# Two out-projection chunks started between the steps of the last attention head

**Trace summary.** How to read it: one execution, slowest core, us unless ns; L and a number is a source line. 1 busy time by engine, 2 the same in 40 slices (tenths; PEclk the granted TensorE clock), 3 DMA queues, 4 the chain that set the end, 5 groups by cost and what they waited for, 6 DMA issues and landing times.

```text
span 1578.8 us, 20926 instructions
## 1 busy us (share of the span) xinstructions
PE 1173.8 (74%) x8440; PEld 759.5 (48%) x8440; DVE 626.3 (40%) x1110; ACT 150.0 (10%) x354; POOL 111.4 (7%) x143
## 2 busy tenths in 40 slices
PE   2298899999997998876757757757757757756755
PEld 2187788888885887523313213313323313313311
DVE  6476766665884101445313213213213213213213
ACT  3000312122212101020000000000000000000001
POOL 4232111111111000000000000000000000000000
PEclk9598999999998999897988887878888888888888
DMA  9997999989995634799999999999999999999995
GB/s 312 348 349 254 346 372 366 366 304 308 373 373 197 249 124 177 286 423 426 397 423 425 423 424 425 423 423 427 422 424 426 423 423 426 423 423 426 423 423 232
DMA packets 142584, 577.75 MB, mean 366 GB/s; under 512 B 10318, under 2 KB 75980, under 8 KB 101068
## 3 DMA queue, kind: packets, MB, share of 16 engines
q1 hardware_dynamic: 115644, 474.37, 75.5%
q0 software_dynamic: 26896, 102.77, 18.1%
HBM read 575.02 MB, written 2.10 MB: 366 GB/s over the span
## 4 chain that ended last, share of the span: by engine, by line
PE 50%; DMA 39%; DVE 6%; another core or an unknown queue 2%; ACT 1%; issue 1%; SPq 0%; DVEq 0%; ACTq 0%
DMA ring<-in_moe_w_gu_dram 23%; DMA ring<-in_moe_w_d_dram 11%; PE psum L522 11%; PE psum L703 7%; PE psum L637 7%; PE psum L532 5%; PE psum L679 5%; PE psum L732 4%; DMA ring<-in_da_w_in_dram 4%; PE psum L752 4%; DVE arena L973 2%; PE psum L563 2%; PE psum L503 1%; PE psum L455 1%
## 5 line engine op out<-in xcount | busy, mean ns | idle before, releaser
L703 PE MATMUL psum<-ring,ada_ring 128*32 128x256 f32 x4000 | 299.5, 450 | 172.1 <-DMA ring<-in_moe_w_gu_dram 172.1
L703 PEld LDWEIGHTS psum<-ring,ada_ring 128*32 128x32 f32 x4000 | 134.7, 121 | 331.1 <-DMA ring<-in_moe_w_gu_dram 223.8
L973 DVE SCALAR_TENSOR_TENSOR arena<-ada_ring,silu_c,arena 128x512 f32<-128x512 f32 x360 | 270.6, 752 | 27.8 <-DMA ada_ring<-in_ada_w_dram 16.3
L732 PE MATMUL psum<-ring,arena 128*32 128x512 f32 x1024 | 170.3, 811 | 32.1 <-ACT arena L900 16.6
L522 PE MATMUL psum<-region_b,ring 128*128 128x256 f32 x768 | 167.8, 379 | 0.0
L522 PEld LDWEIGHTS psum<-region_b,ring 128*128 128x128 f32 x768 | 145.0, 190 | 19.2
L1280 DVE TENSOR_TENSOR arena<-psum,arena 32x512 f32<-32x512 f32 x112 | 76.9, 687 | 194.7 <-PE psum L732 192.0
L1269 DVE TENSOR_SCALAR arena<-arena 128x128 f32<-128x128 f32 x32 | 7.3, 227 | 356.4 <-ACT arena L895 356.4
L400 POOL DMA_DIRECT2D ada_ring<-in_ada_w_dram x128 | 98.0, 768 | 369.9 <-DVE arena L973 362.6
L637 PE MATMUL psum<-ring,region_a 128*128 128x256 f32 x512 | 114.9, 386 | 0.9 <-ACT region_a L820 0.9
L732 PEld LDWEIGHTS psum<-ring,arena 128*32 128x32 f32 x1024 | 38.6, 135 | 140.4 <-issue 87.8
(11 more groups left out here) (200 smaller groups left out, 717.9 us busy)
## 6 DMA issues: line engine op xcount, KB each, us to landing
ring<-in_moe_w_gu_dram SPq DMA_DIRECT2D x125, 2048.0 KB, 26.0
ring<-in_moe_w_d_dram SPq DMA_DIRECT2D x64, 2048.0 KB, 25.6
ada_ring<-in_ada_w_dram POOLq DMA_DIRECT2D x64, 1024.0 KB, 9.8
ring<-in_da_w_in_dram SPq DMA_DIRECT2D x24, 2048.0 KB, 27.7
ada_ring<-in_ada_w_dram POOLq DMA_DIRECT2D x64, 512.0 KB, 9.7
ring<-in_da_w_out_dram SPq DMA_DIRECT2D x8, 2048.0 KB, 26.6
region_a<-in_x_dram SPq DMA_DIRECT2D x1, 2048.0 KB, 13.3
region_b<-in_x_dram POOLq DMA_DIRECT2D x1, 2048.0 KB, 8.1
```

What stands on the lines that cost most here:

```text
L703: last = mm(psum[32 * n:32 * n + 32, B_GU, 0:256].rearrange("p (a b) -> p a b", a=2), x_items[:, k, SLOTS * i:SLOTS * (i + 1)], w[:, :, n ...
L732: last = mm(psum[32 * n:32 * n + 32, B_D + i % 2, :], hid_t[:, k, :], w[:, kk, n, :], start=k == 0, stop=k == FT - 1)
L973: ins = v.scalar_tensor_tensor(out=acc[:, par, :], in0=w, scalar=silu_c[:, k:k + 1], in1=acc[:, par, :], op0=ALU.mult, op1=ALU.add)
```

**Starting point.**

- median of 3 runs: 1578.09 us (1577.83 to 1581.13)
- the profiled execution: its own time, span: 1580.5 us, 1578.8 us
- TensorE matmul, weight load: 1173.8 us (74%), 759.5 us (48%)
- VectorE, ScalarE, GpSimd: 626.3, 150.0, 111.4 us
- DMA: 577.75 MB, 366 GB/s over the span
- chain that ended last: PE 50%, DMA 39%, DVE 6%
- out-projection matmuls (L637): 512, 114.9 us busy

**Reference program.**

```python
mod = (cond @ ada_w + ada_b)                      # shifts, scales and gates, from c
sh1, sc1, g1, sh2, sc2, g2 = jnp.split(mod, 6)
hm = rms_norm(x, norm1_g) * (1.0 + sc1) + sh1
q, k, v = jnp.split(hm @ w_in, 3)                 # per head: two q, two k of 128, one v of 256
s = q @ k.T
p = softmax(s - slope * dist)
o = rms_norm((p[0] - lam * p[1]) @ v, subln_g) * (1.0 - lam_init)
x = x + g1 * (concat_heads(o) @ w_out)            # the out-projection
hf = rms_norm(x, norm2_g) * (1.0 + sc2) + sh2
x = x + g2 * hierarchical_moe(hf, ...)            # 32 experts, all weights read
return rms_norm(x, final_g)
```

**Change tried.** The first fourteen contraction steps of chunk 0 and of chunk 1 (those of heads 0 to 6) are done in pieces between the three steps of the last head, and the last two of both behind it. The gate is then spread behind chunk 1's end, and the loop goes on with chunk 2. Since one accumulation of a bank is now open over other work, only its first matmul starts the bank. The chunks and the gate's spreads lie in other PSUM banks (B_Q to B_MOD are banks 0, 1, 2, 3, 5, 6, 7).

```diff
@@ -166,6 +166,8 @@
         EARLY_STEP = (0, 0, 1, 2, 3, 4)
         EARLY_BANK = (B_Q, B_K, B_S + 1, B_V, B_AT, B_O)
         B_LOGIT = 2
+        OUT_BANK = (B_Q, B_K, B_AT, B_O, B_S, B_S + 1, B_AT, B_O)
+        GATE1_BANK = (B_V, B_S, B_S + 1, B_MOD)
         B_G, B_GU, B_HT, B_D = 0, 4, 5, 6
 
         C_G, N1_G, F_G, SUB_G, LAM = 0, 16, 32, 48, 50
@@ -598,11 +600,35 @@
                 mm(psum[:, b, :], ones[:], diag[:, 4 * n:4 * n + 4, :].rearrange("p a b -> p (a b)"),
                    start=True, stop=True).then_inc(gate_spread, 1)
 
+            def out_part(ch, k0, k1):
+                n = QKV_CH + ch
+                for a in range(TT):
+                    for k in range(k0, k1):
+                        last = mm(psum[:, OUT_BANK[ch], VD * a:VD * (a + 1)], attn_t[:, k, P * a:P * (a + 1)],
+                                  slot16(n % RING)[:, k, :], start=k == 0 and a == 0, stop=k == KT - 1,
+                                  skip_group_check=True)
+                if k1 == KT:
+                    last.then_inc(w_used, 1)
+
+            def out_loaded(ch):
+                n = QKV_CH + ch
+                pe.wait_ge(w_loaded[n % RING], 16 * (n // RING + 1))
+
+
+            done_k = 2 * (HEADS - 1)
+            pe.wait_ge(ot_copied, done_k - 2)
+            out_loaded(0)
+            out_part(0, 0, done_k - 2)
             transpose_probs(last_head)
+            out_part(0, done_k - 2, done_k)
             attend(last_head, 1)
+            out_loaded(1)
+            out_part(1, 0, 6)
             transpose_out(last_head)
-
+            out_part(1, 6, done_k)
             pe.wait_ge(ot_copied, 2 * HEADS)
+            out_part(0, done_k, KT)
+            out_part(1, done_k, KT)
 
             def transpose_x1(ch):
                 pe.wait_ge(x1_ready, ch + 1)
@@ -627,35 +653,28 @@
                                   stop=ch == OUT_CH - 1 and k == 1, skip_group_check=True)
                 last.then_inc(logits_added, 1)
 
-            for ch in range(OUT_CH):
-                n = QKV_CH + ch
-                pe.wait_ge(w_loaded[n % RING], 16 * (n // RING + 1))
-                if ch >= 4:
+            pe.wait_ge(diag_ready, 1)
+            pe.wait_ge(qkv_ready, QKV_CH)
+            sum_mod(23, 1)
+            for i, b in enumerate(GATE1_BANK):
+                if b == B_MOD:
+                    pe.wait_ge(mod_ready, 24)
+                spread_diag(i, b)
+            for ch in range(2, OUT_CH):
+                out_loaded(ch)
+                if ch >= 6:
                     pe.wait_ge(y_read, ch - 3)
-                for a in range(TT):
-                    for k in range(KT):
-                        last = mm(psum[:, 3 + ch % 4, VD * a:VD * (a + 1)], attn_t[:, k, P * a:P * (a + 1)],
-                                  slot16(n % RING)[:, k, :], start=k == 0, stop=k == KT - 1)
-                last.then_inc(w_used, 1)
-                if ch == 0:
-                    pe.wait_ge(diag_ready, 1)
-                    pe.wait_ge(qkv_ready, QKV_CH)
-                    sum_mod(23, 1)
-                    for i, b in enumerate((B_Q, B_K, B_V, B_MOD)):
-                        if b == B_MOD:
-                            pe.wait_ge(mod_ready, 24)
-                        spread_diag(i, b)
-                if ch == 1:
+                out_part(ch, 0, KT)
+                if ch == 2:
                     pe.wait_ge(gate_ready, 4)
                     pe.wait_ge(router_loaded, 96)
                     for k in range(KT):
                         last = mm(psum[:, B_MOD, 0:36], mod[:, SH2 + k:SH2 + k + 1].to_broadcast([P, P]),
                                   router_w[:, k, :], start=k == 0, stop=k == KT - 1)
                     last.then_inc(bias_spread, 1)
-                if ch >= 1:
-                    transpose_x1(ch - 1)
-                if ch >= 2:
-                    add_logits(ch - 2)
+                    transpose_x1(0)
+                transpose_x1(ch - 1)
+                add_logits(ch - 2)
             add_logits(OUT_CH - 2)
             transpose_x1(OUT_CH - 1)
             add_logits(OUT_CH - 1)
@@ -857,7 +876,7 @@
             copy_probs(HEADS - 1)
             norm_out(HEADS - 1)
             copy_out(HEADS - 1)
-            for n, b in enumerate((B_Q, B_K, B_V, B_MOD)):
+            for n, b in enumerate(GATE1_BANK):
                 keep_gate1(n, b)
             for ch in range(OUT_CH):
 
@@ -1102,7 +1121,7 @@
                 dve.wait_ge(w_used, QKV_CH + ch + 1)
                 if ch:
                     dve.wait_ge(x1_ready, ch)
-                v.tensor_tensor(y_tmp, psum[:, 3 + ch % 4, :].rearrange("p (a n) -> p a n", a=TT),
+                v.tensor_tensor(y_tmp, psum[:, OUT_BANK[ch], :].rearrange("p (a n) -> p a n", a=TT),
                                 gate1[:, cols].unsqueeze(1).to_broadcast([P, TT, VD]), ALU.mult).then_inc(y_read, 1)
                 dve.wait_ge(y_read, ch + 1)
                 v.tensor_tensor(x_res[:, :, cols], x_res[:, :, cols], y_tmp, ALU.add).then_inc(x1_ready, 1)
```

**Predicted.** TensorE was taken to set the pace until the experts' weights take over. Idle time 9.60 us, chunk 2.63 and attend 1.81 made 14.0, plus an estimated 1.5, 15.5 won; predicted 1562.6 us, between 1560.5 and 1566.0.

**Effect.** The edit saved 0.9% of the run time.

| | before | changed |
|---|---|---|
| median, 4 runs each | 1579.21 us (1577.83 to 1581.13) | 1565.37 us (1563.44 to 1566.41) |
| ratio | | 0.991 (95%: 0.9893 to 0.9927) |
| profiled execution: its own time, span | 1580.5, 1578.8 us | 1563.44, 1561.7 us |
| TensorE matmul, weight load | 1173.8, 759.5 us | 1173.0, 759.4 us |
| out-projection matmuls (512) | 114.9 us | 112.6 us |

What follows compares the result with a forecast made beforehand.

Steps and rivals of the forecast that it cites:

- The idle time, 9.60 us: TensorE's waits after the last head's scores, 4.82, 0.69, 3.16 and 0.93 us, were to be filled with moved chunk steps.
- The pieces: Moved steps in the last head's gaps: twelve about 10.4 us, two 1.7, six 5.2, eight 6.9, covering the waits.
- Attend (the last head's product with v) and the first chunk get back 1.81 and 2.63 us: Last head's attend, 3.78 us, and first out-projection chunk, 16.61, were to reach full pace, 1.97 and 13.98.
- a short gap and slow transposes: Beside the last head's waits: a 0.4 us gap and slow transposes, together an estimated 1.5 us won.
- The new banks and gate spreads cost nothing: In the changed out-projection, banks and gate spreads keep their number and should add no time.
- The gain reaches the end whole: Expert weight stream, 877 us at 421 GB/s, starts earlier by what the chunks gain, with the same bytes left.
- The strongest way to slower: TensorE's clock falls for the moved chunks: three at double cost add about 42 us, near 1604; slower given 0.02.

**Why the prediction was right.**

The main cause: the last attention head left TensorE idle four times, and the change fills those gaps with out-projection work that had to be done anyway. The change took the kernel from 1579.21 to 1565.37 us, 13.8 us, where 15.5 was forecast. It was hit narrowly: the time lies 0.6 us under the upper bound of the forecast, 1566.0, and timed a second time the changed kernel took 1567.18 us, against 1580.33 before. With the new banks and order kept but both chunks behind the last head, the waits of 4.82, 0.69, 3.16 and 0.93 us came back and the kernel took 1582.63 us against 1580.33 before: nothing of the gain was left. With chunk 0 alone interleaved, 8.4 us were won, to 1571.92 us.

- *The idle time, 9.60 us, goes.* Right. The changed trace shows TensorE busy 20.00 of the 20 us around the last head, against 9.98 before. The pieces were sized rightly too: twelve steps were put at 10.4 us and took 10.53, two at 1.7 and took 1.89, six at 5.2 and took 5.34, and each outlasts the wait it covers.
- *Attend (the last head's product with v) and the first chunk get back 1.81 and 2.63 us, and about 1.5 us comes from a short gap and slow transposes.* Right. Attend went from 3.78 to 1.89 us, the short gap of 0.43 us is gone and the transposes take 1.20 us instead of 2.40. Counted from the preceding head's last step, chunk 4 (the fifth of the out-projection's eight) starts 15.91 us earlier, against 15.5. That the slow work is the clock's doing, and not that of late weights, was shown by filling the gaps of the kernel before with 27 matmuls whose results nobody reads: attend fell to 1.98 us, the first chunk to 13.98, the clock stayed at 1.00 and 3.1 us were won. Before, the granted clock was 0.50 where attend ran and 0.51 where the first chunk began (1.00 is the 2.4 GHz level, 0.50 the 1.2 GHz one). The Trainium skill, "TensorE: Matmul & The Clock Gate", section "What's actually happening", says that the clock is halved by default and that activity releases it. The traces agree for this stretch, with attend at 3.78 us behind waits and at 1.89 or 1.98 us without them; the falls to 0.66 and 0.83 with TensorE recorded busy, told in the last section, they leave unexplained.
- *The new banks and gate spreads cost nothing.* Right for the kernel as changed, whose clock is 1.00 there. It is no rule: the same order without the interleaving came out 2.3 us slower (0.5 to 3.5), and the one trace of it, of its slowest run, has a stretch at 0.66 clock behind the router's bias product. That the order brings this about was not shown.
- *The gain reaches the end whole, because the weight stream starts earlier with the same bytes left.* Right as a mechanism; that it arrives whole was not shown. After the routing the stream starts again at 629 us instead of 645 and then runs at 421 GB/s in both traces, and across five edited kernels, one of them timed twice, the time follows the start of chunk 4 (+2.73 to -15.91 us) with +2.3 to -13.8. But the two timed comparisons of the changed kernel gave 13.8 us (11.5 to 16.9) and 13.2 us (9.6 to 14.9) against 15.91 in the trace, and the second interval ends below that. Some 2 us may be lost behind the chunks. Two profiles of the changed kernel differ by 3.1 us from chunk 3 to the end, so where is open.
- *The strongest way to slower, a clock at its lower level for the moved chunks, ending near 1604 us.* It did not happen: the clock was 1.00 in every stretch from 475 to 611 us of the changed trace.

**What to carry to other kernels.**

Where one engine sets the pace and a dependent chain at the end of a stage leaves it waiting, look for the part of the next stage whose inputs are complete and cut it into pieces just longer than each wait; the price is an accumulation held open in PSUM and banks to hold it. Count the slow work behind each wait as well as the wait: here 10.03 us of idle time (the four waits and one of 0.43) brought 15.91 us by the start of chunk 4. Whether such a gain reaches the end is read from the stage behind it: if its transfers wait for buffers that this stage frees, and run at one rate afterwards, most of it arrives: here 13 to 14 us of 15.91.

**What the runs showed of the hardware.**

TensorE's clock also fell where the trace shows no idle time. With both chunks behind the last head it was 0.66 from 543 to 553 us, TensorE busy 10.00 of 10 us, and with only 18 unread matmuls in the gaps of the kernel before 0.83 from 528 to 538 us, again fully busy. Each time the engine had just done the router's bias product, 32 records of matmuls of 36 columns, 3.66 us long at full pace. The kernel before, the changed kernel, the one with chunk 0 alone interleaved and the one with 27 unread matmuls do the same product and kept 1.00 behind it. What decides was not tried.
